# Layer 0 of a two-layer hybrid decoder: the first gate projected ahead of the second values, two pairs of maps scaled on GpSimd

## The edit

G1 is now sections 40 to 47 and V2 48 to 55. The gate's work on ACT and DVE up to the product with G1 moves to sections 47 to 51; its product with group A's output stays behind, at 57 and 58. Since `gt` is in use earlier, group A's output is kept in the second values' tile until V2 is copied there. The maps of pairs 4 and 5 are scaled by GpSimd, transposed two sections later (52, 53 and 56, 57), and their products with V2 stand at sections 57 and 58. Three weight pieces are split one section earlier or later.

```diff
-    out += [(c, p, s) for c in (K2, Q2, V2, G1) for p in range(4) for s in range(2)]
+    out += [(c, p, s) for c in ((K2, Q2, V2, G1) if layer else (K2, Q2, G1, V2)) for p in range(4) for s in range(2)]
...
-EARLY = {24: 14, 27: 16, 28: 13, 29: 12, 30: 10, 31: 9, 32: 12, 33: 11, 35: 12, 36: 10,
+EARLY = {24: 14, 27: 16, 28: 13, 29: 12, 30: 9, 31: 9, 32: 13, 33: 12, 35: 12, 36: 10,
...
-RING = [{K1: 0, Q1: 1, V1: 2, K2: 0, Q2: 1, V2: 0, G1: 1, G2: 0, O0: 1, O1: 2},
+RING = [{K1: 0, Q1: 1, V1: 2, K2: 0, Q2: 1, V2: 1, G1: 0, G2: 0, O0: 1, O1: 2},
...
-def gate_lags(c, s):
-    return (2, 5, 6, 8) if c == G1 else (2, 3, 3 if s else 5, 4 if s else 6)
+def gate_lags(layer, c, s):
+    if c == G1:
+        return (2, 5, 5, 6, 8) if layer else (2, 4, 11, 12, 14)
+    return (2, 3, 3, 5, 6) if s == 0 else (2, 3, 3, 3, 4)
...
 def pv_lag(j):
-    return 6 if group(j) == 0 else 7
+    return 6 if group(j) == 0 else {4: 11, 5: 8}.get(j, 7)
...
+def turn_lag(j):
+    return 6 if j in (4, 5) else 4
...
-    out += [("probs", j, o) for o in range(2) for j in pairs_at(layer, g, 4 + o) if group(j)]
+    out += [("probs", j, o) for o in range(2) for j in range(4, PAIRS) if PAIR_AT[j] + turn_lag(j) + o == STEPS * layer + g]
...
-        y_tok = gt[:, :, :].rearrange("p a b -> p (a b)").rearrange("p (h t d) -> p h t d", h=4, t=2)
+        y_flat = val[:, 1, :, :].rearrange("p a b -> p (a b)")
+        y_tok = y_flat.rearrange("p (h t d) -> p h t d", h=4, t=2)
...
+                act.wait_ge(prob_ok, M)
...
-                            if group(j) == 1:
+                            if j in (6, 7):
                                 scale_map(j, o)
...
                 nc.vector.tensor_tensor(g, b[:, :], g, ALU.mult).then_inc(free_dve, 1)
+
+            def gate_mix(layer, c, s):
+                n, blk, g, _, ys = gate_of(layer, c, s)
                 if layer == 0 and c == G1:
                     dve.wait_ge(turn_act, turned_free(("subln", s)))
...
+            def scale_map(M):                       # on GpSimd
+                pool.wait_ge(inv_ok, M - 7)
+                for tile, cs in enumerate((slice(0, P), slice(P, MAPW))):
+                    i = nc.gpsimd.tensor_scalar(probs[:, M % 4, cs], probs[:, M % 4, cs], stat[:, M % 4, 4 + tile:5 + tile],
+                                                0.0, ALU.mult, ALU.add)
+                i.then_inc(prob_ok, 1)
...
                 nc.gpsimd.tensor_tensor(b, b, dilated, ALU.add).then_inc(bias_ok, 1)
+                if M >= 12:
+                    scale_map(M - 4)
```

More of the change, by code:

```diff
@@ L709, in _ @@
                             act.wait_ge(ms_ok, PARTS[3])
-                            nc.scalar.activation(sq[:, :, :], gt[:, :, :], ACT.Square, scale=P ** -0.5).then_inc(sq_ok, 1)
+                            nc.scalar.activation(sq[:, :, :], y_flat.rearrange("p (a b) -> p a b", a=2), ACT.Square, scale=P ** -0.5).then_inc(sq_ok, 1)
                         if c == "subln" and at == SUBLN_AT[0] - 4:
@@ L715, in _ @@
                             n = 4 * layer + 2 * (c - G1) + s
-                            if done_at(layer, c, s) + gate_lags(c, s)[0] == at:
+                            if done_at(layer, c, s) + gate_lags(layer, c, s)[0] == at:
                                 act.wait_ge(g_sig, n + 1)
                                 nc.scalar.activation(gt[:, s, :], gt[:, s, :], ACT.Exp).then_inc(g_gate, 1)
-                            if in_parts(layer, c) and done_at(layer, c, s) + gate_lags(c, s)[2] == at:
+                            if in_parts(layer, c) and done_at(layer, c, s) + gate_lags(layer, c, s)[3] == at:
                                 act.wait_ge(y_ok, n + 1)
@@ L1004, in _ @@
                                 t = norm_scale(n, 8)
-                                flat = gt[:, :, :].rearrange("p a b -> p (a b)").rearrange("p (h d) -> p h d", h=8)
+                                flat = y_flat.rearrange("p (h d) -> p h d", h=8)
                                 nc.vector.tensor_tensor(flat, flat, t.unsqueeze(2).broadcast_to([P, 8, P]),
@@ L1030, in _ @@
                         for s in range(2):
-                            sig, product, _, low = gate_lags(c, s)
+                            sig, product, gated, _, low = gate_lags(layer, c, s)
                             if done_at(layer, c, s) + sig == at:
@@ L1035, in _ @@
                                 gate_product(layer, c, s)
+                            if done_at(layer, c, s) + gated == at:
+                                gate_mix(layer, c, s)
                             if in_parts(layer, c) and done_at(layer, c, s) + low == at:
```

## The program it belongs to

```python
# D_MODEL 1024, SEQ 256, DEPTH 2, BATCH 1, all float32
for layer in range(DEPTH):
    shift, scale, gate = split(silu(c) @ w_mod[layer] + b_mod[layer], 3)
    hdn = rms_norm(x, norm_w[layer]) * (1 + scale) + shift
    q1, k1, v1, g1, q2, k2, v2, g2 = split(hdn @ w_in[layer], 8)      # eight chunks of 512 columns
    if layer % 2 == 0:
        y1 = diff_attention(q1, k1, v1, ...)     # group A: 4 heads of 128, difference of two softmaxes,
                                                 # then an RMS norm over each head (subln)
        y2 = dilated_attention(q2, k2, v2, ...)  # group B: 8 heads of 64, softmax with a bias by distance
    else:
        y1, y2 = moba_attention(q1, k1, v1, ...), stick_breaking_attention(q2, k2, v2)
    y = concatenate([y1 * silu(g1), y2 * silu(g2)]) @ w_out[layer]
    x = x + gate * y
```

## Where the time went without the edit

| | before |
|---|---|
| time, median of 3 runs | 325.1 us (324.76 to 325.23) |
| the profiled execution's own time | 324.23 us |
| its span | 322.4 us |
| granted TensorE clock, mean | 0.997 |
| PE busy | 299.4 us (93%) |
| DVE busy | 235.2 us (73%) |
| ACT busy | 196.9 us (61%) |
| POOL busy | 16.2 us (5%) |
| chain that ended last | PE 68%, DVE 12%, ACT 9%, DMA 5%, issue 3% |

### Its profile

The page is one execution under the profiler, slowest core; times in us unless marked ns, Lnnn a source line. Parts: engine busy times, 40 slices in busy tenths (PEclk is TensorE's granted clock), DMA queues, the critical chain, the costliest instruction groups (busy, mean ns, idle before and its releaser), DMA issues.

```text
span 322.4 us, 4790 instructions
## 1 busy us (share of the span) xinstructions
PE 299.4 (93%) x1709; PEld 237.6 (74%) x1709; DVE 235.2 (73%) x480; ACT 196.9 (61%) x401; POOL 16.2 (5%) x24
## 2 busy tenths in 40 slices
PE   3498998999998999989999999999999999899995
PEld 2476876777555688886576888888987799798783
DVE  3898999998886697698957457989773547638633
ACT  3625568736745687998256446556664798959400
POOL 0000000000000942020000000000000000000000
PEclk9999999999999999999999999999999999999998
DMA  7999999495678958688752315679547148000011
GB/s 253 363 401 411 405 406 399 147 328 180 248 265 255 332 203 317 216 329 320 260 196 65 133 65 195 209 256 305 209 155 277 48 143 273 23 0 2 0 67 65
DMA packets 19879, 70.31 MB, mean 218 GB/s; under 512 B 2192, under 2 KB 2576, under 8 KB 19856
## 3 DMA queue, kind: packets, MB, share of 16 engines
q1 hardware_dynamic: 19280, 67.91, 58.4%
q0 software_dynamic: 576, 2.10, 1.7%
HBM read 68.95 MB, written 1.05 MB: 217 GB/s over the span
## 4 chain that ended last, share of the span: by engine, by line
PE 68%; DVE 12%; ACT 9%; DMA 5%; issue 3%; SPq 1%; ACTq 0%; DVEq 0%
PE proj L1082 46%; PE score L1082 13%; DMA raw<-in_w 5%; PE mixed L1082 5%; DVE raw L771 4%; DVE w_lo L751 3%; PE turned L1127 2%; ACT w_hi L478 2%; PE turned L1109 2%; DVE y L946 1%; DVE gt L938 1%; DVE probs L1021 1%; ACT y L502 1%; ACT gt L627 1%; SPq L449 1%
## 5 line engine op out<-in xcount | busy, mean ns | idle before, releaser
L751 DVE TENSOR_TENSOR w_lo<-raw,w_hi 128x1024 fp32r<-128x1024 f32 x68 | 82.3, 1222 | 14.1 <-ACT w_hi L478 13.6
L478 ACT ACTIVATE w_hi<-raw 128x1024 fp32r<-128x1024 f32 x68 | 70.6, 1050 | 17.8 <-DMA raw<-in_w 16.7
L1082 PE MATMUL proj<-w_hi,hy_hi 128*128 128x512 f32 x144 | 60.0, 417 | 4.8 <-DVE hy_lo L805 4.4
L771 DVE CUSTOM_DVE_ANT_0 raw<-raw,c_rows 128x1024 f32<-128x1024 f32 x48 | 59.0, 1251 | 0.0
L1082 PE MATMUL proj<-w_lo,hy_hi 128*128 128x512 f32 x144 | 56.9, 395 | 0.0
L1082 PE MATMUL proj<-w_hi,hy_lo 128*128 128x512 f32 x144 | 56.8, 394 | 0.0
L1082 PE MATMUL proj<-hy_hi,w_hi 128*128 128x256 f32 x176 | 52.5, 298 | 0.0
L1082 PE MATMUL proj<-hy_lo,w_hi 128*128 128x256 f32 x176 | 49.7, 283 | 0.0
L1082 PE MATMUL proj<-hy_hi,w_lo 128*128 128x256 f32 x176 | 49.7, 283 | 0.0
L1082 PEld LDWEIGHTS proj<-w_hi,hy_hi 128*128 128x128 f32 x144 | 27.5, 191 | 13.0 <-issue 3.9
L1082 PEld LDWEIGHTS proj<-hy_hi,w_hi 128*128 128x128 f32 x176 | 33.6, 191 | 2.1 <-issue 2.1
(11 more groups left out here) (147 smaller groups left out, 439.8 us busy)
## 6 DMA issues: line engine op xcount, KB each, us to landing
raw<-in_w SPq DMA_DIRECT2D x76, 512.0 KB, 4.7
raw<-in_w_mod SPq DMA_DIRECT2D x48, 512.0 KB, 5.7
xs<-in_x SPq DMA_DIRECT2D x1, 1024.0 KB, 5.2
qT<-in_w POOLq DMA_DIRECT2D x2, 512.0 KB, 6.5
kT<-in_w POOLq DMA_DIRECT2D x2, 512.0 KB, 8.4
out_x<-xs SPq DMA_DIRECT2D x4, 256.0 KB, 2.0
cst<-in_constants SPq DMA_DIRECT2D x1, 520.0 KB, 6.3
logits<-in_a_lambda SPq DMA_DIRECT2D x1, 128.0 KB, 12.1
```

The lines of the kernel that those rows point to most:

```text
L478: nc.scalar.activation(w_hi[:, slot(n), :, :], raw_tile(("w", n)), ACT.Copy).then_inc(hi_done, 1)
L751: nc.vector.tensor_tensor(w_lo[:, slot(n), :, :], raw_tile(("w", n)), w_hi[:, slot(n), :, :], ALU.subtract).then_inc(lo_done, 1)
L771: nc.vector.tensor_tensor_reduce(out=tile, in0=tile, in1=c_rows[:, :], scale=1.0, scalar=0.0, op0=ALU.mult, op1=ALU.add, accum_out=col(V_M ...
L1082: return nc.tensor.matmul(o, a, b, start=start, stop=stop, skip_group_check=True)
```

## A guess before measuring

The prediction took TensorE to bound the stretch, busy for 93% of the span. Prompt copies of 1.8 us plus 4.5 us for the late one, less 1.8 us gained, made it 4.5 us slower: 329.6 us, between 325.2 and 332.5.

## On the chip

The edit cost 3.5% of the run time.

The changed kernel takes 335.66 us (median of 4 runs, 335.46 to 337.49) beside 324.93 us for the kernel before in the same session: a ratio of 1.0352, 95% interval 1.033 to 1.0374. It is 10.7 us slower. The profiled execution took 337.49 us, its span is 335.7 us, at a mean granted clock of 0.978.

A forecast was written before the change was run, and what follows sets the result against it.

The forecast's parts named there:

- its sign: Whole kernel: slower, by 4.5 us at 329.6 us, with a chance of 0.77 for slower.
- That the gate's work would make ScalarE's copy late: Sections 47 to 53: ScalarE's copy of the first normalised tile comes late, by about 2 us plus 2 to 4 us more.
- What is gained and what the shared transposes cost: TensorE's waits for group B's maps go, 1.8 us gained; at sections 52 and 53 two prompt copies cost 1.8 us.
- TensorE now feels it: Sections 52 and 53: transposes sharing bank `turned` each wait for ScalarE's copy; prompt copies cost 0.9 us each, lateness adds 4.5 us.
- its sum: Whole kernel: 1.8 us for prompt copies plus 4.5 us for the late one, less 1.8 us gained: 4.5 us slower.
- That the delay can be added up from the lengths of the passes: Sections 47 to 53: ScalarE gains 5.0 us of passes, loses some 3.0 us; VectorE gains three passes of about 0.7 us.

## Afterwards

### Why the prediction was right in its sign and too small

The main cause, shown: the first gate's passes now stand ahead of the norm and the weight splits and make ScalarE and VectorE some 6.6 us late at sections 47 to 52 of layer 0, and the three split sections that the diff moves by one put a weight load behind that late work. The load of the weight piece of section 52 is issued at 124.02 us, when VectorE's reduction of section 50 frees its buffer; before, that section's piece was loaded from 110.68 us on. TensorE waits 8.7 us for it and then works at half clock until 136 us. Of the 10.7 us the moved splits are worth 3.2 to 4.6 us, the lengths of the gate's passes 3 to 4 us, and 3.3 us are explained only in part.

How late the two engines are shows in where the logits of pair 5 begin: at 117.31 us before, 117.47 with only the new splits in the kernel before, 122.78 with only the old splits put back in the changed kernel, 119.06 with its gate passes cut to 8 of 512 columns as well, and 123.91 in the changed kernel. So the gate's passes make most of the delay, and the moved splits bring TensorE to wait for it at a load.

- **That the gate's work would make ScalarE's copy late: right.** The forecast said that ScalarE's copy of the first normalised tile (group A's output) would come some 4.5 us later than a prompt one. With the old split sections put back alone the kernel took 331.48 us and TensorE waited 6.2 us for that copy, 5.3 us more than the 0.9 of a prompt one. In the changed kernel itself the wait for the load hides this one. With the gate's work on both engines cut to 8 of 512 columns as well, the wait fell to 2.8 us and the time to 327.66 us: that work is worth 3.8 us. With the new splits it is worth 3.4 us (332.26 for 335.66).
- **What is gained and what the shared transposes cost: right.** The forecast set 1.8 us gained, TensorE's waits for ScalarE of 1.3 and 0.5 us, against 1.8 us for two prompt copies. The waits went; the copies cost 0.9 us each.
- **The step that failed: "TensorE now feels it" only through the copies.** The forecast let the late work reach TensorE only where it transposes into the bank `turned`; its sum had no term for the weight loads. The diff moves three split sections by one, and the prediction passed over that, though the same table orders the loads and so decides which buffer each load waits for. Instead, TensorE waited 8.7 us for a load. With the old sections for those three pieces the changed kernel takes 4.2 us less (331.48 for 335.66; 0.5 us of it may be the sessions, the kernel before having taken 324.41 and 324.93). With the gate's work cut, they are worth 4.6 us (327.66 for 332.26), and in the kernel before 3.2 us (324.41 for 327.59). So in all three pairs the moved sections cost 3 to 5 us.
- **The second missing term: the clock.** The sum counted idle time at its face value. After the wait of 8.7 us TensorE is granted 0.50 of its clock from 124 to 136 us, and the work of that stretch takes 4.2 us more in the profiled execution. The Trainium skill gives the same two levels ("TensorE: Matmul & The Clock Gate", section "What's actually happening"): the array runs at 1.2 GHz after idling and at 2.4 GHz when busy. The trace agrees, with 0.50 there and 1.00 ahead of the wait.
- **That the delay can be added up from the lengths of the passes: half right.** The forecast counted 5.0 us of ScalarE's passes less 3.0 us that it loses, and three passes of VectorE. With ScalarE's passes alone cut to 8 columns the kernel still took 333.61 us. A pass of 0.21 us waited 2.28 us for VectorE, and the weight split behind it waited too.

Left open: with the gate's work cut and the old order of loads the kernel is still 3.3 us slower than before (327.66 for 324.33). The trace shows a wait of 2.8 us for the first copy and a clock of 0.87 between 124 and 132 us there. That copy begins at 122.45 us, 121.07 before, and the logits ahead of it at 119.06. TensorE did not wait for GpSimd's scaling: the two maps that it transposed at 123.26 and 128.19 us had been scaled by 114.59 and 119.48 us. But beside that scaling VectorE's low part of a weight piece and its reduction took 1.67 and 1.31 us, where both took 1.22 before; that is 0.5 of the 1.75 us by which the logits are late. How the rest divides between the cut passes, which keep their places in the line, and the transposes placed together was not tried apart.

### What to carry to other kernels

In a kernel of in-order queues, work moved to an earlier place delays all that stands behind it there, and that includes the operations that free load buffers: follow each one to the load that it releases, and to who needs that load. A table that looks like fine tuning may also fix the order of a ring of buffers; recompute the order before and after, and look for a load whose buffer is freed by a slower engine. When two waits end close together, taking one away uncovers the other: here, with the load queued two sections earlier, 8.7 us for a load became 7.3 us for a copy, and the time fell only from 335.66 to 333.1 us.

### What the runs showed of the hardware

GpSimd's scaling of one map, two passes, took 0.83 us while VectorE was mostly in PSUM or idle and 2.68 us while VectorE split weights and reduced a tile in SBUF. Timeline after, POOL:

```profile
115.38 0.83 POOL L1086 TENSOR_SCALAR probs<-probs,stat 128x128 f32<-128x128 f32 x2 [2.58 <-DVE stat L880]
...
128.26 2.68 POOL L1086 TENSOR_SCALAR probs<-probs,stat 128x128 f32<-128x128 f32 x2 [2.40 <-DVE stat L880]
```

The Trainium skill ("SBUF — State Buffer", section "SBUF: two separate sides") has the two engines exclude one another at a shared pair of SBUF ports when VectorE reads two SBUF inputs. The trace fits that, with 2.68 us for 0.83. Two runs with the gate's work cut to 8 columns fit it too: in both the scaling of the second map begins at 116.72 us, and it took 2.76 us with the old split sections, where VectorE splits a weight piece beside it, and 0.83 us with the new ones, where VectorE is idle until 117.45 us. That the ports are the reason is not shown by either. TensorE transposed the slow map of the changed kernel at 143.73 us and did not wait for it.

The half clock outlasted its cause: TensorE worked again from 127.34 us, yet the granted clock stayed at 0.50 until about 136 us, with a wait of 0.9 us in between.
